# Hybrid decoder layer on eight cores: fourth convolution tap on VectorE, gates by Sigmoid with a folded bias, V' fetched later

## The diff under test

The fourth tap of `conv4` is no longer a matmul: VectorE multiplies the shifted input by the tap and adds it while it evacuates PSUM. The convolution's bias is left out there and comes back in two places: sixteen small products of the gate matrices with the bias (as a bf16 value and its remainder, in `LB`) give the gates' bias, and the input gate adds it in its own product, (x + bias) * i. For that, i and r are Sigmoid outputs and no longer Tanh; the constants of the decay are doubled and the square root takes 1 - exp(2 log_a) directly. Some copies of transposed tiles, the transposes of tile 9, the statistics of group 15, the fetches of V' and the wait ahead of the output projection move.

```diff
-            T_AT = {2: (9, None), 3: (10, 11), 4: (12, 13), 5: (14, 15), 6: (16, None), 7: (None, None)}
+            T_AT = {2: (None, 9), 3: (10, 11), 4: (12, 13), 5: (14, 15), 6: (16, None), 7: (None, None)}
...
-                for k in range(4):
+                for k in range(3):
                     ins = e.matmul(b[:, 0:n], lhsT=dg4[:, j * 4 + k, :], rhs=XL[j % 2][:, o + k:o + k + n],
-                                   start=(k == 0), stop=(k == 3))
+                                   start=(k == 0), stop=(k == 2))
...
+            e.wait_ge(S.v_lb, 2)
+            e.wait_ge(S.v_vh, 8)
+            for j in range(8):
+                e.matmul(PSB[5][:, 2 * j:2 * j + 2], lhsT=wga[:, j, :], rhs=LB[:, j, :], start=True, stop=True)
+            for j in range(8):
+                ins = e.matmul(PSB[5][:, 16 + 2 * j:18 + 2 * j], lhsT=wgx[:, j, :], rhs=LB[:, j, :], start=True, stop=True)
+            ins.then_inc(S.t_gb, 1)
             for j in range(8):
                 xp(j, 0)
...
                 if m == 0:
-                    stats(15)
                     conv4(True, 7, 0)
                     conv4(True, 7, 1)
                 elif m == 1:
+                    stats(15)
                     gates(True, 7, 0)
...
-            e.wait_ge(S.v_pw, 16)
...
+                if cc == 8:
+                    e.wait_ge(S.v_pw, 16)
                 for dsl in range(4):
+                    if cc == 0 and dsl < 3:
+                        e.wait_ge(S.v_pw, 13 + dsl)
                     outproj(0, dsl, cc)
...
             for i in range(1, 6):
+                if i == 2:
+                    copy_t(1)
                 squares(i)
-                copy_t(i - 1)
+                if i != 2:
+                    copy_t(i - 1)
                 root(i)
...
-                             func=AF.Tanh, bias=vcol("hga", j), scale=0.5).then_inc(S.a_r, 1)
+                             func=AF.Sigmoid, bias=vcol("gb", j)).then_inc(S.a_r, 1)
...
-                             func=AF.Tanh, bias=vcol("hgx", j), scale=0.5).then_inc(S.a_i, 1)
+                             func=AF.Sigmoid, bias=vcol("gb", 8 + j)).then_inc(S.a_i, 1)
...
-                e.activation(out=x, in_=r, func=AF.Exp, scale=vcol("cexp", j), bias=vcol("cexp", j)).then_inc(S.a_m2, 1)
-                e.activation(out=r, in_=r, func=AF.Exp, scale=vcol("ch", j), bias=vcol("ch", j)).then_inc(S.a_a, 1)
+                e.activation(out=x, in_=r, func=AF.Exp, scale=vcol("cexp", j)).then_inc(S.a_m2, 1)
+                e.activation(out=r, in_=r, func=AF.Exp, scale=vcol("ch", j)).then_inc(S.a_a, 1)
...
-                e.activation(out=x, in_=x, func=AF.Sqrt, bias=vcol("qtr"), scale=-0.25).then_inc(S.a_m, 1)
+                e.activation(out=x, in_=x, func=AF.Sqrt, bias=vcol("one"), scale=-1.0).then_inc(S.a_m, 1)
...
+            e.wait_ge(S.t_gb, 1)
+            e.tensor_reduce(out=vcol("gb", 0, 16), in_=PSB[5][:, 0:32].rearrange("p (a b) -> p a b", b=2), axis=AX.X,
+                            op=ALU.add).then_inc(S.v_gb, 1)
+            e.wait_ge(S.v_gb, 1)
+            e.tensor_tensor(out=vcol("gb", 0, 16), in0=vcol("gb", 0, 16), in1=vcol("bga", 0, 16),
+                            op=ALU.add).then_inc(S.v_gb, 1)
...
-                e.tensor_scalar(out=(XO if own else XP)[:, t0:t0 + n], in0=PSB[chain_bank("cv", own, j, t)][:, 0:n],
-                                scalar1=vcol("lcb", j), scalar2=None, op0=ALU.add).then_inc(S.v_xc, 1)
+                o = TP + t0 if own else t0
+                e.scalar_tensor_tensor(out=(XO if own else XP)[:, t0:t0 + n], in0=XL[j % 2][:, o + 3:o + 3 + n],
+                                       scalar=vcol("lcw", 4 * j + 3), in1=PSB[chain_bank("cv", own, j, t)][:, 0:n],
+                                       op0=ALU.mult, op1=ALU.add).then_inc(S.v_xc, 1)
...
-                e.scalar_tensor_tensor(out=i[:, t0:t0 + n], in0=i[:, t0:t0 + n], scalar=1.0, in1=x[:, t0:t0 + n],
+                e.scalar_tensor_tensor(out=i[:, t0:t0 + n], in0=x[:, t0:t0 + n], scalar=vcol("lcb", j), in1=i[:, t0:t0 + n],
                                        op0=ALU.add, op1=ALU.mult).then_inc(S.v_i, 1)
...
+            ship_v(3)
+            ship_v(4)
             fetch_v(0)
-            ship_v(3)
-            fetch_v(1)
-            ship_v(4)
             ship_v(5)
-            fetch_v(2)
             ship_v(6)
             ship_v(7)
+            fetch_v(1)
+            fetch_v(2)
             fetch_v(3)
```

More of the change, by code:

```diff
@@ L28 @@
 SEMS = (
-    "v_on t_t1 t_t2 v_t1 v_t2 v_one d_vd2 v_xo d_dg4 d_wout0 d_wout1 d_wout2 d_wout3 d_dg0 d_dg1 t_np v_np v_row d_x0 d_x1 d_x2 d_x3 d_vecs d_flag d_npre d_wga d_wgx "
+    "v_lb t_gb v_gb v_on t_t1 t_t2 v_t1 v_t2 v_one d_vd2 v_xo d_dg4 d_wout0 d_wout1 d_wout2 d_wout3 d_dg0 d_dg1 t_np v_np v_row d_x0 d_x1 d_x2 d_x3 d_vecs d_flag d_npre d_wga d_wgx "
     "d_win0 d_win1 d_win2 d_win3 d_win4 d_win5 d_pw d_npost d_xe0 d_xe1 d_out0 d_out1 "
@@ L150, in build_program @@
     for nm, w in (("b_in", 40), ("lcb", 8), ("bga", 8), ("bgx", 8), ("lam", 8), ("pwb", 8),
-                  ("cdbP", 64), ("lnwP", 64), ("lnbP", 64)):
+                  ("cdbP", 64), ("lnwP", 64), ("lnbP", 64), ("lcw", 32)):
         VC[nm] = c
@@ L154, in build_program @@
     NVEC = c
-    for nm, w in (("cexp", 8), ("ch", 8), ("hga", 8), ("hgx", 8), ("qtr", 1), ("tmp", 8), ("eps", 1),
+    for nm, w in (("cexp", 8), ("ch", 8), ("gb", 16), ("tmp", 8), ("eps", 1),
                   ("one", 1), ("flag", 1), ("hst", 8), ("hin", 8), ("ssq", 54), ("osq", 56)):
@@ L183, in build_program @@
         onesblk = place("onesblk", (128,), BF16)
+        LB = place("lb", (8, 2), BF16)
         MU = place("mu", (128,), F32)
@@ L465, in conv31 @@
                 if g4 == 0:
-                    e.wait_ge(S.v_vh, 8)
+                    e.wait_ge(S.v_gb, 1)
                 else:
@@ L660, in _ @@
             sigmoid_b(0, 1)
+            copy_t(8)
             sigmoid_b(1, 1)
-            copy_t(8)
             sigmoid_h(0)
@@ L746, in casts @@
                              func=AF.Square).then_inc(S.a_c2, 1)
-            e.wait_ge(S.v_set, 12)
+            e.wait_ge(S.v_set, 9)
+            e.wait_ge(S.v_gb, 2)
             e.wait_ge(S.v_hb, 17)
@@ L836, in _ @@
             e.memset(vcol("eps"), EPS).then_inc(S.v_set, 1)
-            e.memset(vcol("qtr"), 0.25).then_inc(S.v_set, 1)
             e.memset(vcol("osq", 0, 56), 0.0).then_inc(S.v_set, 1)
             e.wait_ge(S.d_vecs, 16)
[L840 to L843, removed]
+            e.tensor_copy(out=LB[:, :, 0], in_=vcol("lcb", 0, 8)).then_inc(S.v_lb, 1)
+            e.wait_ge(S.v_lb, 1)
+            e.tensor_tensor(out=LB[:, :, 1], in0=vcol("lcb", 0, 8), in1=LB[:, :, 0], op=ALU.subtract).then_inc(S.v_lb, 1)
             def prep(i):
@@ L918, in _ @@
             prep(12)
+            glu(2, 1)
             copy_t(9)
-            glu(2, 1)
             glu_h(2)
@@ L949, in _ @@
             e.wait_ge(S.a_lam, 2)
-            e.tensor_scalar(out=vcol("cexp", 0, 8), in0=vcol("tmp", 0, 8), scalar1=-8.0, scalar2=None,
+            e.tensor_scalar(out=vcol("cexp", 0, 8), in0=vcol("tmp", 0, 8), scalar1=-16.0, scalar2=None,
                             op0=ALU.mult).then_inc(S.v_set, 1)
-            e.tensor_scalar(out=vcol("ch", 0, 8), in0=vcol("tmp", 0, 8), scalar1=-4.0, scalar2=None,
+            e.tensor_scalar(out=vcol("ch", 0, 8), in0=vcol("tmp", 0, 8), scalar1=-8.0, scalar2=None,
                             op0=ALU.mult).then_inc(S.v_set, 1)
+            e.wait_ge(S.t_gb, 1)
+            e.tensor_reduce(out=vcol("gb", 0, 16), in_=PSB[5][:, 0:32].rearrange("p (a b) -> p a b", b=2), axis=AX.X,
+                            op=ALU.add).then_inc(S.v_gb, 1)
+            e.wait_ge(S.v_gb, 1)
+            e.tensor_tensor(out=vcol("gb", 0, 16), in0=vcol("gb", 0, 16), in1=vcol("bga", 0, 16),
+                            op=ALU.add).then_inc(S.v_gb, 1)
             def evac_xp(j, t):
@@ L1363, in _layout @@
              cols(inp["b_gate_x"][0], 8), cols(inp["lru_lambda"][0], 8), cols(inp["conf_pw_b"][0], 8),
-             phases(inp["conf_dw_b"][0]), phases(inp["conf_ln_w"][0]), phases(inp["conf_ln_b"][0])]
+             phases(inp["conf_dw_b"][0]), phases(inp["conf_ln_w"][0]), phases(inp["conf_ln_b"][0]), lcw]
     for p_ in parts:
```

## The program it belongs to

```python
hn = rms_norm(h, pre_norm_w)                      # (B, 2064, 2048)
z = hn @ w_in + b_in                              # 5 * 1024 columns
x_lru, g_lru = z[..., :1024], z[..., 1024:2048]
u_conf, g_conf = z[..., 2048:4096], z[..., 4096:]
# branch A: depthwise conv of 4 taps, gates, linear recurrence
xc = causal_depthwise_conv(x_lru, lru_conv_w, lru_conv_b)
r = sigmoid(xc @ w_a + b_a); i = sigmoid(xc @ w_x + b_x)    # 16 heads of 64
log_a = -8 * r * softplus(-lam); a = exp(log_a)
u = sqrt(-expm1(2 * log_a)) * (i * xc)
y_lru = linear_scan(a, u) * silu(g_lru)           # h[t] = a[t] h[t-1] + u[t]
# branch B: GLU, depthwise conv of 31 taps, LayerNorm, silu, projection
v = u_conf[..., :1024] * sigmoid(u_conf[..., 1024:])
v = silu(layer_norm(causal_depthwise_conv(v, dw_w, dw_b)))
y_conf = (v @ pw_w + pw_b) * silu(g_conf)
out = h + rms_norm(concat(y_lru, y_conf) @ w_out, post_norm_w)
```

## The kernel as it stood

| what | us |
|---|---|
| time, median of 3 runs (lowest to highest) | 639.94 (639.47 to 640.53) |
| profiled execution, its own time | 639.23 |
| its span, slowest core (all: 630.2 to 637.7) | 637.7 |
| TensorE busy | 590.8 |
| VectorE busy | 319.1 |
| ScalarE busy | 302.5 |
| GpSimd busy | 85.6 |

### Profiler output for the unedited kernel

One profiled execution on the slowest core, in us unless ns is written; L12 is line 12 of the kernel. 1 busy time (PEld: TensorE's weight loads), 2 busy tenths in 40 slices (PEclk: granted clock), 3 DMA queues, 4 the chain that ended last, 5 costly groups with the idle time before them and its releaser, 6 DMA issues.

```text
span 637.7 us, 11047 instructions; the slowest of 8 cores (630.2 to 637.7 us)
## 1 busy us (share of the span) xinstructions
PE 590.8 (93%) x3928; PEld 323.7 (51%) x3928; DVE 319.1 (50%) x467; ACT 302.5 (47%) x466; POOL 85.6 (13%) x129
## 2 busy tenths in 40 slices
PE   4589799599999999999999999989999999999995
PEld 1578655255555555555555555544555444444442
DVE  4345464352123474839393938477725723443453
ACT  2357566252114666574848484725996003122121
POOL 1000020000101131313131413142110000000000
PEclk9999999799999999999999999999999999999998
DMA  7996389996696453555353534258999400633342
GB/s 178 240 260 202 139 166 243 219 187 118 113 171 109 75 94 62 91 106 101 65 103 61 101 67 83 34 85 137 161 174 175 195 1 34 228 134 133 133 166 98
DMA packets 30406, 83.56 MB, mean 131 GB/s; under 512 B 11249, under 2 KB 11377, under 8 KB 26993
## 3 DMA queue, kind: packets, MB, share of 16 engines
q0 software_dynamic: 11952, 43.52, 39.6%
q1 hardware_dynamic: 18402, 39.34, 19.5%
HBM read 115.82 MB, written 10.55 MB: 198 GB/s over the span
## 4 chain that ended last, share of the span: by engine, by line
PE 67%; DMA 9%; DVE 9%; ACT 8%; issue 5%; DVEq 0%; POOL 0%; ACTq 0%; SPq 0%; POOLq 0%
PE ps L319 34%; PE ps L592 17%; DMA win<-w_in_r 5%; PE ps L582 4%; DMA xs<-xo 4%; PE ps L471 3%; PE ps L444 3%; DVE ip L1002 2%; PE ps L310 2%; ACT L732 1%; DVE ip L997 1%; ACT xmp L732 1%; DVE xmp L982 1%; ACT rp L727 1%; PE ps L480 1%
## 5 line engine op out<-in xcount | busy, mean ns | idle before, releaser
L319 PE MATMUL ps<-hnt,win 128*128 128x512 bf16 (+3 forms) x1616 | 298.6, 342 | 15.3 <-DMA win<-w_in_r 7.5
L319 PEld LDWEIGHTS ps<-hnt,win 128*128 128x128 bf16 x1616 | 142.4, 101 | 144.6 <-issue 22.9
L815 ACT ACTIVATE jk<-ps 128x512 bf16<-128x512 f32 x32 | 19.1, 597 | 110.3 <-PE ps L592 110.0
L319 PE MATMUL ps<-hntp,win 128*128 128x32 bf16 (+2 forms) x640 | 67.9, 258 | 3.5 <-DVE hntp L863 3.1
L592 PE MATMUL ps<-wout,yl 128*128 128x512 bf16 x256 | 60.0, 379 | 1.2 <-DVE yc L1134 1.2
L592 PE MATMUL ps<-wout,yc 128*128 128x512 bf16 x256 | 60.0, 379 | 0.0
L319 PEld LDWEIGHTS ps<-hntp,win 128*128 128x128 bf16 x640 | 44.7, 98 | 24.0 <-issue 3.9
L1177 POOL DMA_DIRECT2D win<-w_in_r x40 | 21.4, 536 | 224.6 <-PE ps L319 192.8
L618 ACT ACTIVATE jk<-xs 128x2048 bf16<-128x2048 f32 (+1 forms) x17 | 32.4, 1905 | 27.8 <-DMA xs<-xo 23.3
L1145 DVE TENSOR_TENSOR outt<-ps,npost 128x512 f32<-128x512 f32 x32 | 22.0, 690 | 46.1 <-ACT jk L815 46.0
L592 PEld LDWEIGHTS ps<-wout,yl 128*128 128x128 bf16 x256 | 25.0, 98 | 31.6 <-issue 1.6
(11 more groups left out here) (120 smaller groups left out, 665.7 us busy)
## 6 DMA issues: line engine op xcount, KB each, us to landing
win<-w_in_r POOLq DMA_DIRECT2D x40, 512.0 KB, 7.1
dg<-taps POOLq DMA_DIRECT2D x16, 640.0 KB, 7.3
xs<-xo SPq DMA_DIRECT2D x8, 1024.0 KB, 12.4
xs<-xp SPq DMA_DIRECT2D x8, 1024.0 KB, 9.7
wout<-w_out POOLq DMA_DIRECT2D x16, 512.0 KB, 14.2
xe<-xo SPq DMA_DIRECT2D x8, 1024.0 KB, 5.8
out<-outt SPq DMA_DIRECT2D x32, 256.0 KB, 2.2
vd<-v SPq DMA_DIRECT2D x8, 264.0 KB, 9.2
```

The costliest lines, as they stand in the source:

```text
L319: ins = e.matmul(out, lhsT=WIN[q % NWIN][:, k, :], rhs=rhs(k), start=(k == 0), stop=(k == KT - 1))
```

## Forecast, written ahead of the run

The prediction took a closed ring of waits between engines, about as long as a round, as the bound. 639.9 + 10.5 - 1.2 gives 649, rounded down to 648 us; range 637 to 656, with 0.73 for slower.

## On the chip

Run time went up by 1.5%.

The changed kernel took 649.62 us against 640.24 us in the same comparison. The ratio is 1.0147, 95% interval 1.0132 to 1.0162: 1.5% slower.

A forecast was written before the change was run, and what follows sets the result against it.

The forecast's parts named there:

- table loads that Sigmoid brought: In the rounds, loads were expected ahead of the own part's gates and its decay; Exp, Tanh, Exp needs one load.
- The prediction's sum: Whole kernel: 639.9 + 10.5 - 1.2 gives 649 us, rounded down to 648.
- 2.6 us more behind the rounds: At the ends of the kernel, Sigmoid and Silu in turn may add 2.6 us.
- The load in front of the own part's gates: In each round, ScalarE loads a table where TensorE already waits: 1.28 us a round.
- the one in front of the own part's decay: In each round, a second table load, mostly hidden in ScalarE's 1.17 us gap.
- The ring: Eight rounds, 190 to 427 us: closed waits among ScalarE, TensorE and VectorE, about as long as a round (30.7 us).
- first round still bound by TensorE: First of the eight rounds: TensorE-bound, so the sum of 649 us was rounded down to 648.
- VectorE's scalar operand: In VectorE's products of each round: some 0.2 us, part of 1.5 us in each of seven rounds.
- the moves: At the ends: output projection's wait saves 1.2 us; early copies may give 2 us, small bias products cost about as much.
- the LayerNorm chain: At the ends: putting statistics behind a projection saves nothing, as the chain behind them stays where it was.

## Afterwards

### Why the prediction was right

It said 648 us, slower, and the kernel took 649.6 us. The mechanism of the loss was the measured one; that the number came so near is partly luck, as the last point shows.

- **The main cause: table loads that Sigmoid brought.** The forecast was that Exp, Tanh, Exp shares one table and Exp, Sigmoid, Exp doesn't. The trace has 25 more loads of 1.28 us (16 at the gates, 7 at the decay, 2 at the last gate's Silu). With Tanh put back in the changed kernel, nothing of its schedule touched, it took 634.8 us: the loads cost 14.8 us, more than the whole loss. The prediction's sum had 9.0 us for them, 1.28 us in each of seven rounds; it named 2.6 us more behind the rounds and left them out of the sum. The load in front of the own part's gates has the full price, since TensorE waits for that gate (1.20 us, 0.42 before) and the next casts (ScalarE's copies of the large convolution's result) wait for TensorE; the one in front of the own part's decay is mostly hidden in an idle gap of ScalarE. Sigmoid in the own part's gates alone, which brings these two, gave a round of 31.99 us against 30.53 us, and a time of 650.1 us. How the 1.46 us divide between the two is read from the traces; no run has one without the other.
- **The third load of a round, ahead of the previous part's gates, was missing from the forecast.** It costs a round 0.06 us directly, though TensorE waits 1.1 us for it: the idle time that the taken tap had left takes it in. Sigmoid in these gates alone cost 2.9 us (637.7 against 634.8 us with Tanh throughout). On the slowest core of the profiled execution that is 3.3 us in the rounds, nearly all of it in two whose granted clock fell, and 1.3 us behind them, less 2.1 us of an earlier start.
- **The ring and not TensorE sets the round.** The step was that the idle times of ScalarE, TensorE and VectorE close a ring on which the small convolution doesn't lie, so that taking a quarter of it from an engine busy for 29.75 of 30.54 us (the prediction read 29.9 of 30.7) gives next to nothing in the rounds. Done alone, it lowered the busy time to 28.9 us and left the round at 30.54 us; the time fell by 1.5 us, not by 8. For a first round still bound by TensorE the prediction rounded down by 1 us; 0.8 us was measured before the rounds had settled.
- **VectorE's scalar operand, put at 0.2 us a round and 1.4 us in all, cost nothing net.** Its products did grow (692 to 751 ns for 512 columns), but Exp without a bias operand shrank (1253 to 1162 ns on the previous part), and with Tanh throughout the round was 30.53 us.
- **The term that was mis-sized: the moves.** The moved pieces are copies of tiles, the fetches of V', the LayerNorm's statistics behind a projection, and the wait ahead of the output projection. The prediction let them give 1.2 us in all, because "the LayerNorm chain behind them stays where it was" and the early copies would be eaten by the bias products. The moves alone, in the kernel before, gave 6.3 us, a kernel of 634 us. The failed step is the LayerNorm chain. ScalarE's logarithm, its next link, stands in program order behind the gates and the Silu of the second projection, which wait for TensorE; so when TensorE no longer stood still for 2.3 us ahead of the statistics, the whole chain moved forward by 2.5 us. On two cores of the kernel before, the slowest among them, the granted clock had also fallen to 0.73 and 0.70 behind that wait, which cost 1.7 us more; without the wait it stayed at 1.00. Ahead of the output projection 1.4 us came, where 1.2 us were forecast. The remaining 0.8 us is an earlier start of the rounds, which lies within the spread of the cores.
- **So the sum came out near by errors of opposite sign.** Moves and tap took 6.3 and 1.5 us off, where 1.2 and 1 us were forecast; the loads added 14.8 us, where loads and scalar operand had 10.5 us in the sum. The single parts don't add exactly: tap, small products and the rest, on top of the moves, changed nothing measurable (634.8 against 634 us, overlapping intervals). Between the slowest cores of the profiled executions the loads cost 10.4 us from the first convolution of 31 taps to the last round's square root (227.2 against 216.8 us) and 7.1 us from there to the pointwise projection (84.3 against 77.2 us; on five cores 81.2, so 4.0 us), where 2.6 us were thought possible; in front of the seventh gate projection TensorE waits 3.0 us, and 0.3 us with Tanh. The changed kernel's core started that stretch 3.0 us earlier, for a reason that no run shows, which leaves 14.5 us between these two executions.

### What to carry to other kernels

Before a function of ScalarE is replaced by an equal one, look which table its neighbours in program order need: here tanh between two exponentials needed no load, and the same gates by sigmoid cost 14.8 us. Work taken from an engine that is 97% busy can still be worth nothing, if idle brackets lead from engine to engine around a closed ring as long as the round; a delay of 1.28 us on that ring is paid every time, and one off it is not. A short wait of the busiest engine at the head of a phase may move every chain that program order ties behind it, so count it in full: here a wait of 2.3 us cost 2.5 us, and 4.1 us where the clock fell behind it.

### What the runs showed of the hardware

A table load takes 1283 ns, and what follows starts at once: the decay ends at 342.09, the load runs from 342.10 and the gate starts at 343.39 us. The Trainium skill (ScalarE: Activation LUTs, "What ACT_TABLE_LOAD costs") states the 1283 ns too, and about 1380 ns of drain for every switch; no row here shows such a drain, and with Sigmoid in the own part's gates alone the round grew by 1.46 us for two loads, one of them mostly hidden.

In the rounds of the changed kernel TensorE's clock falls at times, which it doesn't in the kernel before. Stretches of 3 us of the changed kernel, around such a fall:
```profile
388.00:391.00 3.00, 3.00 (x16) 1.44 (x15) 3.00 (x3) 1.84 (x3) 2.53 (x2) 1.00 0.93 168
391.00:394.00 3.00, 1.19 (x6) 0.29 (x3) 2.38 (x7) 1.84 (x3) 1.33 (x2) 1.00 0.01 3
394.00:397.00 3.00, 2.87 (x8) 1.08 (x9) 3.00 (x4) 1.31 (x3) 0.35 (x1) 0.52 0.02 5
397.00:400.00 3.00, 3.00 (x33) 2.27 (x32) 2.48 (x3) 0.99 (x2) 0.53 (x1) 0.91 0.02 3
```
and two around the same place of an earlier round:
```profile
327.00:330.00 3.00, 1.19 (x6) 0.29 (x3) 2.69 (x7) 1.84 (x3) 1.68 (x2) 1.00 0.01 3
330.00:333.00 3.00, 2.86 (x20) 1.75 (x21) 3.00 (x4) 1.90 (x5) 0.29 (x2) 1.00 0.03 5
```
After a stretch in which TensorE worked 1.19 of 3 us, waiting once for the evacuation of the small convolution and once for the previous part's gate, the granted clock was 0.52 in the next, about the lower level of 1.2 GHz, and a block of 8 matmuls of 512 columns took 3.45 us in place of 1.89. The same pattern in the round from 321 us was followed by no fall; so it strikes some rounds and some cores only. From 230 to 410 us the mean granted clock was 0.97 on seven cores and 0.98 on one in the changed kernel, and 1.00 on all in the kernel before and with Sigmoid in the own part's gates alone. A round with such a fall was 0.3 to 1.0 us longer in the changed kernel and 1.3 to 1.7 us longer with Sigmoid in the previous part's gates alone. Behind the rounds the kernel before has such falls itself, on two of eight cores, right behind TensorE's 2.3 us wait for the last casts; there one cost 1.7 us. Why one round is struck and the next isn't stays open.
